# Order of squares and sums of squares in the turns between the sub-layers of a two-layer trunk

**Profiler page.** One profiled execution on the slowest core, in us unless ns is written; L12 is line 12 of the kernel. 1 busy time (PEld: TensorE's weight loads), 2 busy tenths in 40 slices (PEclk: granted clock), 3 DMA queues, 4 the chain that ended last, 5 costly groups with the idle time before them and its releaser, 6 DMA issues.

```text
span 2326.6 us, 44059 instructions
## 1 busy us (share of the span) xinstructions
PE 2275.5 (98%) x17790; PEld 2187.0 (94%) x17790; DVE 1213.0 (52%) x2055; ACT 818.3 (35%) x1392; POOL 891.1 (38%) x390
## 2 busy tenths in 40 slices
PE   8999999999999999999999999999999999999998
PEld 7999999899769899999999999999996789999998
DVE  5333379868480633338153333996857534333502
ACT  4333232443454422232243323325335543323321
POOL 2443444334314343434434344443441244334352
PEclk7999999999999999999999999999999999999999
DMA  6222269422211222237312222882231022222422
GB/s 231 90 88 90 81 218 316 166 82 82 77 35 55 66 88 90 81 128 244 117 56 89 90 81 94 298 303 87 86 109 52 10 64 82 90 87 84 166 90 74
DMA packets 71237, 262.79 MB, mean 113 GB/s; under 512 B 8736, under 2 KB 10144, under 8 KB 70624
## 3 DMA queue, kind: packets, MB, share of 16 engines
q1 hardware_dynamic: 71136, 261.39, 33.8%
HBM read 257.91 MB, written 3.45 MB: 112 GB/s over the span
## 4 chain that ended last, share of the span: by engine, by line
PE 75%; issue 11%; DVE 5%; POOL 4%; ACT 3%; DMA 1%; SPq 1%; POOLq 0%; DVEq 0%; ACTq 0%
PE ps L682 21%; PE ps L678 21%; PE ps L679 21%; POOL w_lo L545 4%; DVE wide_v L1585 2%; PE ps L688 1%; PE ps L754 1%; PE ps L841 1%; PE ps L1095 1%; PE ps L1118 1%; PE ps L842 1%; PE ps L843 1%; PE ps L1062 1%; DMA x<-in_x 1%; PE ps L1068 1%
## 5 line engine op out<-in xcount | busy, mean ns | idle before, releaser
L545 POOL TENSOR_TENSOR w_lo<-raw,w_hi 128x1024 fp32r<-128x1024 f32 (+1 forms) x304 | 785.8, 2585 | 1256.7 <-ACT w_hi L1209 936.3
L678 PE MATMUL ps<-h_hi,w_hi 128*128 128x272 f32 x3296 | 886.8, 289 | 3.8 <-POOL w_lo L545 3.8
L679 PE MATMUL ps<-h_lo,w_hi 128*128 128x272 f32 x3296 | 889.2, 287 | 0.0
L682 PE MATMUL ps<-h_hi,w_lo 128*128 128x272 f32 x3296 | 685.7, 289 | 0.0
L678 PEld LDWEIGHTS ps<-h_hi,w_hi 128*128 128x128 f32 x3296 | 619.1, 188 | 5.3 <-POOL w_lo L545 5.1
L679 PEld LDWEIGHTS ps<-h_lo,w_hi 128*128 128x128 f32 x3296 | 620.9, 188 | 0.2
L1209 ACT CAST w_hi<-raw 128x1024 fp32r<-128x1024 f32 (+1 forms) x236 | 268.5, 1138 | 832.3 <-PE ps L682 804.2
L682 PEld LDWEIGHTS ps<-h_hi,w_lo 128*128 128x128 f32 x3296 | 519.2, 188 | 0.0
L678 PE MATMUL ps<-u_hi,w_hi 128*128 128x272 f32 x1232 | 333.0, 288 | 1.3 <-POOL w_lo L545 1.3
L679 PE MATMUL ps<-u_lo,w_hi 128*128 128x272 f32 x1232 | 332.5, 289 | 0.0
L1585 DVE CUSTOM_DVE_ANT_0 wide_v<-ada_w,ps,ada_b 128x1024 bf16<-128x1024 f32 x256 | 309.1, 1275 | 23.0 <-DMA ada_w<-in_ada 17.9
(11 more groups left out here) (290 smaller groups left out, 2612.4 us busy)
## 6 DMA issues: line engine op xcount, KB each, us to landing
raw<-in_w_up SPq DMA_DIRECT2D x176, 512.0 KB, 3.5
ada_w<-in_ada SPq DMA_DIRECT2D x128, 512.0 KB, 5.2
raw<-in_w_dn SPq DMA_DIRECT2D x64, 704.0 KB, 5.6
raw<-in_w_mix SPq DMA_DIRECT2D x64, 512.0 KB, 3.5
ada_first<-in_ada SPq DMA_DIRECT2D x10, 512.0 KB, 8.2
ada_first<-in_ada_first SPq DMA_DIRECT2D x6, 512.0 KB, 11.6
x<-in_x SPq DMA_DIRECT2D x4, 544.0 KB, 16.7
rope_tab<-in_rope SPq DMA_DIRECT2D x2, 1088.0 KB, 5.0
```

The costliest lines, as they stand in the source:

```text
L545: pool.tensor_tensor(w_lo[:, slot, 0:width], raw[:, slot, 0:width], w_hi[:, slot, 0:width].bitcast(F32), ALU.subtract).then_inc(lo_done.se ...
L678: pe.matmul(ps[:, bank + t, 0:width[t]], wh, hi[:, n], start=start, stop=False)
L679: pe.matmul(ps[:, bank + t, 0:width[t]], wh, lo[:, n], start=False, stop=False)
L682: last = pe.matmul(ps[:, bank + t, 0:width[t]], wl, hi[:, n], start=False, stop=stop)
```

**Timings so far.**

| | before |
|---|---|
| median of 3 runs | 2330.27 us |
| the profiled execution | 2328.38 us, span 2326.6 us |
| TensorE matmul busy | 2275.5 us (98%) |
| VectorE busy | 1213.0 us (52%) |
| ScalarE busy | 818.3 us (35%) |
| GpSimd busy | 891.1 us (38%) |
| mean granted TensorE clock | 0.983 |

**Task.**

```python
def modulated_pre(x, g, mods, j):
    return rms_norm(x, g) * (1.0 + mods[:, 3 * j + 1, None]) + mods[:, 3 * j, None]

def gated_post(x, o, g, mods, j, coef):
    return x + coef * mods[:, 3 * j + 2, None] * rms_norm(o, g)
...
    h = modulated_pre(x, norm_pre[l, 0], mods, 0)
    x = gated_post(x, swiglu(h, ffn_w1[l, 0], ffn_w3[l, 0], ffn_w2[l, 0]), norm_post[l, 0], mods, 0, 0.5)
    h = modulated_pre(x, norm_pre[l, 1], mods, 1)
    o, st = mixer(h, l)
    x = gated_post(x, o, norm_post[l, 1], mods, 1, 1.0)
    h = modulated_pre(x, norm_pre[l, 2], mods, 2)
    x = gated_post(x, swiglu(h, ffn_w1[l, 1], ffn_w3[l, 1], ffn_w2[l, 1]), norm_post[l, 2], mods, 2, 0.5)
```

**Modification.** TensorE's four sums of the squares 4 to 7 stood behind the low-part products of inputs 1, 3, 5 and 7 of the first weight tile, and the sum of GpSimd's part behind them. Now two stand behind inputs 4 and 6 of the first weight tile, two behind inputs 1 and 6 of the second, and GpSimd's part at the end. The signal that a weight tile is used is given behind its last product, as before. On ScalarE the first square stood behind the fourth scaled input of the second half, and the others between the later ones; now it stands behind the seventh.

```diff
                             last = pe.matmul(ps[:, 2 * w + t, 0:w_t], w_hi[:, w, k * P:(k + 1) * P], h_lo[:, k, n],
                                              start=False, stop=k == KD - 1)
-                        if w == 0 and k % 2:
-                            if k == KD - 1:
-                                last.then_inc(w_used.sem, 1)
-                            pre_sum(l, j, 4 + k // 2)
-                    if w == 0:
-                        early_sum(l, j)
-                last.then_inc(w_used.sem, 1)
+                        if k == KD - 1:
+                            last.then_inc(w_used.sem, 1)
+                        if k in ((4, 6) if w == 0 else (1, 6)):
+                            pre_sum(l, j, 4 + 2 * w + k // 5)
+                early_sum(l, j)
...
                 if l or j:
                     for m in range(KD):
                         scaled(l, j, 1, m)
-                        if m >= 3:
-                            squared(m - 3)
-                    for m in range(KD - 3, KD):
+                        if m >= 6:
+                            squared(m - 6)
+                    for m in range(2, KD):
                         squared(m)
```

**Effect.** Slower: a run takes 0.64% more time than it did.

| | before | after |
|---|---|---|
| median, 17 runs each | 2327.17 us (2324.45 to 2337.19) | 2342.8 us (2338.21 to 2350.87) |
| ratio | 1 | 1.0064, 95% interval 1.0054 to 1.0073 |
| span of the profiled execution | 2326.6 us | 2337.3 us |
| mean granted TensorE clock | 0.983 | 0.984 |

A forecast was written before the change was run, and what follows sets the result against it. In the turns between sub-layers TensorE was taken as held by other engines' operands, lastly VectorE's low parts. Half a microsecond for order, 0.6 for adds and 0.3 for clock gave +1.4 us in five turns, 7 us: 2337 us, range 2328 to 2349.

The forecast's parts named there:

- Slower by over 0.5%: Outcome for the whole kernel's time: slower than before by over 0.5%, chance 0.26.
- no change beyond 0.5%: Outcome for the whole kernel's time: within 0.5% of before, chance 0.70.
- the range's slow side: TensorE's low clock lasting through the sums in the later turns, costing 2 to 3 us a turn.
- The high parts' wait should vanish: TensorE's wait for the second half's high parts, 9.7 us over five later turns, goes with seven scaled inputs first.
- TensorE there meets VectorE: At the low-part products, reached some 1.5 us earlier, TensorE meets VectorE's sixteen subtractions, which take 8.88 us.
- The last low part, plus what stands behind it, sets the end of the turn: After the last operand: one product, sixteen more and three sums; TensorE through at 1925.1, half a microsecond later.
- GpSimd's adds on VectorE's subtractions: All three adds fall on the low-part subtractions in each later turn: about 0.9 us more, 0.6 counted.
- the sweep would begin when it did, whatever ScalarE does: VectorE's sixteen low-part subtractions run from 1910.89 to 1919.77, waiting for VectorE's own chain.
- The low clock: TensorE idles more between operands; sums at the low clock take 1.72 us instead of 0.92; 0.3 us a turn allowed.
- The later root and reciprocal have room: The later root and its reciprocal have some 5 us of room.
- The strongest way to the faster side: Early subtractions run faster, last operand no later, removed wait partly kept: 1 us a turn, 2325 us; over 0.5% faster 0.04.

**Why the prediction was right in direction and range, and low in size.**

The time forecast was 2337 us in a range of 2328 to 2349, and the kernel takes 2342.8. The loss forecast was 7 us and the measured one is 15.6; the two times lie closer than that only because the forecast set out from 2330.3 us, the median of three runs, where seventeen give 2327.2. Slower by over 0.5% had 0.26; no change beyond 0.5% was held likeliest, and the measured loss is 0.64%. That the time is in the range is in part luck: the range's slow side was laid out for a lasting low clock alone, and more than half of the loss has another cause.

**The main cause.** In each of the five later turns TensorE's first sum of squares starts 3.0 us later, at 16.2 us behind the second inversion of the token norms in place of 13.2. From there on TensorE works without a wait, for some nine us in both kernels, so the turn ends later with it: by 2.5 to 3.9 us a turn, 15.1 us in all. The kernel's median grew by 15.6 us; the two profiled executions differ by 10.7, as the stretches outside the turns ran 4.4 us shorter in the one after. The sum starts late because it now stands behind VectorE's fifth low part in place of the second: with TensorE's order alone changed it started at 15.4 to 15.8 us. The later squares add the rest, since all three of GpSimd's adds now fall on VectorE's subtractions, and the fifth low part comes at 15.5 us in place of 15.0. How much this costs hangs on the adds and on the clock. With GpSimd's adds cut to 16 columns in both kernels, which also kept the granted clock at 1.00 in these turns, the change costs 3.9 us in place of 15.6 (5.2 us by the turns). With extra products in TensorE's gaps, the clock was 1.00 there too and the changed kernel took 2334.5 us, 8.3 less, and its turns 7.2 less; the kernel before gained nothing by such filling (2330.8 against 2327.4), its turns 1.2. So of the 15.1 us, taken apart in this order, 5.2 are the new order without the adds, 3.9 the adds at the full clock, and 6.0 the low clock: TensorE was busy for 1.6 of 4 us in the gap of the third turn, and was granted 0.50 there.

**The high parts' wait should vanish: right.** It went from 9.7 to 1.1 us, and TensorE came to the first low-part product 2.0 to 2.5 us earlier (1.5 was forecast).

**TensorE there meets VectorE: right.** The waits for low parts rose from 0.2 to 19.7 us.

**The last low part, plus what stands behind it, sets the end of the turn: wrong, and the step that failed.** The forecast took the last low part, one product, sixteen more and three sums, and found half a microsecond of loss. In the last turn the last low part came 18.07 us behind the inversion, but TensorE got to its product at 1931.01, 19.85 us behind it: it was still working off the first two sums. In the kernel before, too, the chain left VectorE far ahead of the last low part, behind the second, and ran on TensorE alone from there. The operand to start from was the one that the first sum waits behind, the fifth. Counted from there, with TensorE back to back, the trace after gives the whole: 1926.81 plus 9.23 us is 1936.04. With extra products in the gaps of both kernels, so both at the full clock, the turns differ by 9.1 us, 1.8 a turn, where the forecast had half a microsecond for the order and 0.6 for the adds.

**GpSimd's adds on VectorE's subtractions: right, with its size.** About 0.9 us more was forecast for the sweep, of which 0.6 counted; it grew by 1.07 us (8.88 to 9.95). That the sweep would begin when it did, whatever ScalarE does, was wrong: it began 0.55 us sooner, as VectorE's two instructions just before it took 0.26 us in place of 0.82, with GpSimd's first add no longer beside them. What the adds do to the fifth low part rather than to the last was not looked at: in the trace after, its two subtractions take 3.0 us, where those of an input with no add beside them take 0.8. Of this, the Trainium skill says (SBUF — State Buffer, section "Who interferes with whom") that a VectorE instruction with two SBUF inputs contends with a GpSimd instruction that reads SBUF. The traces agree that the two slow each other: the sweep takes 9.95 us beside three adds and 6.7 with the adds cut. Whether it is the reads that collide, no run here separates.

**The low clock: right in kind, mis-sized.** 0.3 us a turn was allowed, and 2 to 3 us a turn named as the slow side. The turns show 1.2 us a turn of difference: with the gaps filled the changed kernel's five turns took 7.2 us less, and those of the kernel before 1.2 less. The forecast took the rise of a sum from 0.92 to 1.72 us, seen before, for a cost of before; it was mostly hidden there, as TensorE at the full clock would have waited for low parts instead. Of this, the Trainium skill says (TensorE: Matmul & The Clock Gate, section "What's actually happening") that the clock gate has two levels and follows how busy the engine has been. The rows agree: 0.50 in the gap, 1.2 of 2.4 GHz, and 1.00 there with the gaps filled.

**The later root and reciprocal have room: right.** The reciprocal came 4.5 to 6 us later in each turn, and TensorE's waits for weights stayed as they were (5.2 us before, 5.1 after).

**The strongest way to the faster side: it did not come about.** The last low part was to come no later, and the kernel to keep part of the removed wait. The low part came 0.5 us later, and even without GpSimd's adds the change lost 1.0 us a turn.

**Both parts lose alone.** With TensorE's order alone the kernel took 2336.9 us, with ScalarE's order alone 2336.7, each against 2328.5: the first puts the sum behind a later low part, the second behind a later square, held by two of GpSimd's adds because there are two buffers. The two don't add up, as both put off the same sum.

The first turn lost 3.9 us where the others lost 2.5 to 3.1: two of its sums ran at the low clock there (1.81 and 1.83 us), and with extra products in the gaps it ended at 23.7 us like the others. Open is the part of the kernel's time outside the turns. The two stretches with the mixers, which no edit touched, took from 289.2 us at a granted clock of 1.00 to 296.3 at 0.97 in the traces of the eight kernels. What sets the clock there was not tried, nor why most executions of the changed kernel took longer than the profiled one (median 2342.8 against 2339.15 us).

**What to carry to other kernels.**

Work whose operand is there early, such as these sums, is worth most where the other operands trickle in one by one: put it early in such a stretch, not late, and count the end from the first place where the engine stops waiting, not from the arrival of the last operand. Before moving work of a third engine (here ScalarE's squares, which release GpSimd's adds), look at what the second engine does at the new place and whether the two slow each other. Judge a low clock by what the engine would do with a full one: in the kernel before it cost next to nothing, as TensorE would only have waited for operands.

**What the hardware showed that was not expected.**

- One of VectorE's subtractions of 128x512 takes 0.74 us (median) and up to 1.86 beside GpSimd's add. The sweep of sixteen instructions took 6.7 us with the adds cut, 8.9 with two full adds beside it and 9.95 with three: 1.1 us for each add, the first of which takes 1.35 us before and 1.91 after, inside the sweep.
- Adding 24 products of 0.13 us a turn, 120 in all, made the changed kernel 8.3 us faster, by keeping the granted clock at 1.00 where it had been 0.50 and 0.66. In the kernel before, seventeen extra products a turn lifted 0.83 and 0.74 to 1.00 and brought nothing (2330.8 against 2327.4 us).
- The mean granted clock is blind to this: 0.983 before, 0.984 after.
- A stretch with a mixer, with the same instructions, took 289.2 us in one trace, at a granted clock of 1.00, and 296.3 in another, at 0.97.
